# Attention by pairs of heads: V stationary in two column tiles, output transposed, meta keys beside the prompt keys

**Profile.** The page is one execution under the profiler, slowest core; times in us unless marked ns, Lnnn a source line. Parts: engine busy times, 40 slices in busy tenths (PEclk is TensorE's granted clock), DMA queues, the critical chain, the costliest instruction groups (busy, mean ns, idle before and its releaser), DMA issues.

```text
span 1569.7 us, 37723 instructions
## 1 busy us (share of the span) xinstructions
PE 1428.9 (91%) x16556; PEld 1105.5 (70%) x16556; DVE 511.2 (33%) x1033; ACT 296.2 (19%) x634; POOL 204.6 (13%) x293
## 2 busy tenths in 40 slices
PE   5899999659988999999999937999999999999996
PEld 2444444236666667677676627999999999999996
DVE  3110100165466467566364652111111111111110
ACT  5201000033322233333332200000001000000000
POOL 3100000021122022022020001111111111111101
PEclk9999999868979999999999957999999999999998
DMA  7021211331011011101010055899999999999992
GB/s 276 14 78 39 78 39 51 107 113 46 22 47 68 26 51 61 58 20 61 16 48 35 6 244 203 320 368 368 367 373 374 369 375 367 363 358 365 372 372 64
DMA packets 40463, 274.03 MB, mean 175 GB/s; under 512 B 9848, under 2 KB 13816, under 8 KB 28108
## 3 DMA queue, kind: packets, MB, share of 16 engines
q1 hardware_dynamic: 33232, 255.33, 42.6%
q0 software_dynamic: 7168, 17.84, 4.7%
HBM read 248.40 MB, written 32.05 MB: 179 GB/s over the span
## 4 chain that ended last, share of the span: by engine, by line
PE 73%; DMA 11%; DVE 8%; issue 4%; ACT 2%; POOL 0%; SPq 0%; POOLq 0%; ACTq 0%; DVEq 0%
PE psum L917 16%; PE psum L690 15%; DMA arena<-in_w 10%; PE psum L943 9%; PE psum L785 8%; PE psum L817 5%; PE psum L847 5%; PE psum L644 3%; PE psum L830 3%; PE psum L730 1%; PE psum L953 1%; PE psum L908 1%; DVE small L1688 1%; PE psum L659 1%; PE psum L771 1%
## 5 line engine op out<-in xcount | busy, mean ns | idle before, releaser
L917 PE MATMUL psum<-arena 128*64 128x96 f32 x8192 | 359.4, 247 | 10.1 <-DMA arena<-in_w 6.5
L917 PEld LDWEIGHTS psum<-arena 128*64 128x64 f32 x8192 | 347.4, 137 | 20.5 <-issue 16.9
L690 PE MATMUL psum<-arena 128*128 128x512 f32 (+1 forms) x576 | 238.3, 574 | 0.0
L690 PEld LDWEIGHTS psum<-arena 128*128 128x128 f32 x576 | 109.0, 190 | 123.6 <-issue 123.6
L943 PE MATMUL psum<-arena 128*64 128x96 f32 x4096 | 177.0, 245 | 1.5 <-issue 1.5
L943 PEld LDWEIGHTS psum<-arena 128*64 128x64 f32 x4096 | 173.0, 136 | 2.0 <-issue 2.0
L785 PE MATMUL psum<-arena 128*128 128x512 f32 x288 | 132.2, 614 | 0.8 <-ACT arena L1149 0.8
L644 PE MATMUL psum<-ident,arena 128*128 128x128 f32 (+1 forms) x468 | 76.2, 312 | 59.9 <-DVE arena L1544 27.2
L644 PEld LDWEIGHTS psum<-ident,arena 128*128 128x128 f32 (+1 forms) x468 | 62.0, 155 | 79.8 <-DVE arena L1544 28.9
L847 PE MATMUL psum<-arena 128*128 128x64 f32 (+3 forms) x848 | 110.0, 275 | 1.4 <-DVE arena L499 0.8
L1234 ACT ACTIVATE arena<-psum,slot_gate 96x1024 f32<-96x1024 f32 x32 | 35.5, 1111 | 387.4 <-PE psum L953 387.4
(11 more groups left out here) (221 smaller groups left out, 1331.7 us busy)
## 6 DMA issues: line engine op xcount, KB each, us to landing
arena<-in_w SPq DMA_DIRECT2D x96, 2048.0 KB, 18.1
arena<-in_x_rows SPq DMA_DIRECT2D x18, 512.0 KB, 5.3
z_rows<-arena SPq DMA_DIRECT2D x9, 980.0 KB, 4.6
arena<-in_w_in SPq DMA_DIRECT2D x1, 7840.0 KB, 23.4
arena<-z_rows SPq DMA_DIRECT2D x9, 768.0 KB, 5.0
out_y<-arena SPq DMA_DIRECT2D x9, 512.0 KB, 2.6
xn_rows<-arena SPq DMA_DIRECT2D x9, 512.0 KB, 3.0
arena<-in_w_out SPq DMA_DIRECT2D x1, 4096.0 KB, 17.1
```

Of the source, the lines that this page charges most:

```text
L690: ins = pe.matmul(o[:, 0:hi - lo], xT[s][:, k, :], w_in[:, k, lo:hi], start=(k == 0), stop=(k == KD - 1))
L917: ins = pe.matmul(o[c:c + CT, j * EB:(j + 1) * EB], w[:, k, j * P + c:j * P + c + CT], x[:, k, :], start=(k == 0), stop=(k == KD - 1))
```

**Old kernel.**

| quantity | value |
|---|---|
| median of 3 runs | 1568.78 us (1565.24 to 1569.75) |
| profiled execution | 1571.6 us, span 1569.7 us |
| granted TensorE clock, mean | 0.941 |
| busy over the span | PE 91%, VectorE 33%, ScalarE 19%, GpSimd 13% |
| chain that ended last | PE 73%, DMA 11%, DVE 8%, issue 4%, ACT 2% |
| PE busy, tenths, in slices 9 to 20 of 40 (353 to 824 us) | 9 9 8 8 9 9 9 9 9 9 9 9 |
| PEclk, tenths, in the same slices | 8 9 7 9 9 9 9 9 9 9 9 9 |
| DMA busy, tenths, in the same slices | 3 1 1 0 1 1 0 1 0 1 0 0 |

**Reference program.**

```python
def attend_block(q, k, v, q_cid, k_cid):
    s = jnp.einsum('bqhe,bkhe->bhqk', q, k).astype(jnp.float32) * MLA_SCALE
    visible = k_cid[None, :] <= q_cid[:, None]          # chunks of 64
    s = jnp.where(visible[None, None], s, -jnp.inf)
    p = jax.nn.softmax(s, axis=-1).astype(v.dtype)
    return jnp.einsum('bhqk,bkhe->bqhe', p, v)

def frame_layer(x, ...):
    ...
    att = attend(q, k, v, cid, jnp.concatenate([ctx_cid, cid]))
    ...                                                 # mLSTM heads give hm
    mix = jnp.concatenate([att.reshape(...), hm.reshape(...)], axis=-1)
    x = x + jnp.einsum('blm,md->bld', mix, lp['w_out'])
    x = x + moe(rms_norm(x, lp['g_ffn']), lp)
```

**Modification.**

- Two heads form a pair. For prompt tiles the values product has V of a head as stationary operand (keys by 64) and the transposed probabilities as the moving one (128 columns); the two heads write to the two halves of the PSUM partitions, their matmuls alternate, and the result comes out transposed. It runs at every second head, for the pair before; `pT` has two buffers.
- The transposes "mxa" go. The inverted sums, spread over 512 columns by VectorE, are transposed instead ("rb", four transposes), ScalarE copies them into `mixT`, and VectorE multiplies by the values there.
- The meta keys lie next to the prompt keys in `KT`, so one run of scores takes both; it is placed so that it is cut evenly at the edges of PSUM banks.
- In the sample tile two heads share the 128 partitions: the scores of the two go to the two halves, one maximum, one exponential and one set of transposes serve both; it has four units in place of eight.

```diff
+def units(n):
+    return HA // 2 if n == 0 else HA
+def unit_at(n, h):
+    return h if n else h // 2 if h % 2 == 0 else None
+def score_start(n):
+    w = key_count(n)
+    return 0 if n == 0 or w <= BANK else (BANK - w // 2 if w <= 2 * BANK else (3 * BANK - w) // 2)
...
-            def scores(n, h):
+            def scores(n, u):
...
-                q = DEC if n == 0 else P
-                blocks = key_blocks(n)
-                o = bank(0, 3)
-                last = blocks[-1]
-                runs = [(i, min(i + BANK, last[0])) for i in range(0, last[0], BANK)]
-                for lo, hi in runs:
-                    k0 = blocks[0][1] * P + lo
-                    pe.matmul(o[0:q, lo:hi], qT[n % 2][:, h, 0:q], KT[:, h, k0:k0 + hi - lo], start=True, stop=True)
-                lo, _, k0, w = last
-                pe.matmul(o[0:q, lo:lo + w], qT[n % 2][:, h, 0:q], KT[:, h, k0:k0 + w],
-                          start=True, stop=True).then_inc(s_full, 1)
+                o, w = bank(0, 3), key_count(n)
+                if n == 0:
+                    runs = [(0, BANK, key_place(0)), (BANK, 2 * BANK, key_place(NC // 2)), (2 * BANK, w, 0)]
+                    for lo, hi, k0 in runs:
+                        for i in range(2):
+                            h = 2 * u + i
+                            ins = pe.matmul(o[i * CH:(i + 1) * CH, lo:hi], qT[0][:, h, 0:DEC],
+                                            KT[:, h, k0:k0 + hi - lo], start=True, stop=True)
+                else:
+                    lo, end = score_start(n), score_start(n) + w
+                    k0 = DEC - lo
+                    while lo < end:
+                        hi = min(end, (lo // BANK + 1) * BANK)
+                        ins = pe.matmul(o[:, lo:hi], qT[n % 2][:, u, :], KT[:, u, k0 + lo:k0 + hi],
+                                        start=True, stop=True)
+                        lo = hi
+                ins.then_inc(s_full, 1)
...
-                        ins = pe.transpose(o[0:w, i * P:i * P + q], probs[0:q, lo:lo + w], ident[0:q, 0:q])
+                        ins = pe.transpose(o[0:w, i * P:(i + 1) * P], probs[:, lo:lo + w], ident[:])
...
-            def values(n, h):
+            def values(n, pair):
...
-                o = bank(4)[0:q, h * VD:(h + 1) * VD]
-                for i, (_, slot, k0, w) in enumerate(blocks):
-                    v = Vmeta[:, h * VD:(h + 1) * VD] if k0 else V[0:w, slot, h * VD:(h + 1) * VD]
-                    ins = pe.matmul(o, pT[0:w, i, 0:q], v, start=(i == 0), stop=(i == len(blocks) - 1))
+                for j, (_, slot, k0, w) in enumerate(blocks):
+                    for i in range(2):
+                        h = 2 * pair + i
+                        v = Vmeta[:, h * VD:(h + 1) * VD] if k0 else V[0:w, slot, h * VD:(h + 1) * VD]
+                        p = pT[i][0:w, j, :] if n else pT[pair % 2][0:w, j, i * DEC:(i + 1) * DEC]
+                        ins = pe.matmul(bank(4)[i * VD:(i + 1) * VD, pair * P:pair * P + q], v, p,
+                                        start=(j == 0), stop=(j == len(blocks) - 1))
                 ins.then_inc(pv_done, 1)
+            def sums_across(n):
+                pe.wait_ge(rinv_ok, n + 1)
+                o = open_bank(("rb", n))
+                for pair in range(HA // 2):
+                    ins = pe.transpose(o[:, pair * P:(pair + 1) * P], rinv[:, pair * P:(pair + 1) * P], ident[:])
+                filled(ins, ("rb", n))
...
                 if now:
                     scores(n, 0)
+                if n >= 1:
+                    sums_across(n - 1)
                 for h in range(HA):
...
-                    if now:
-                        if h:
-                            values(n, h - 1)
-                        probs_transposes(n, h)
-                        if h + 1 < HA:
-                            scores(n, h + 1)
+                    if now and unit_at(n, h) is not None:
+                        if h and h % 2 == 0:
+                            values(n, h // 2 - 1)
+                        probs_transposes(n, unit_at(n, h))
+                        if unit_at(n, h) + 1 < units(n):
+                            scores(n, unit_at(n, h) + 1)
                 for key in filler(n, HA):
                     step(key)
                 if now:
-                    values(n, HA - 1)
+                    values(n, HA // 2 - 1)
...
             def attention_out(n):
-                q = DEC if n == 0 else P
-                dve.wait_ge(s_read, 3 + (n + 1) * HA)
-                link(dve.reciprocal(rinv[0:q], rsum[0:q]))
-                dve.wait_ge(pv_done, (n + 1) * HA)
-                if n:
-                    wait_full(dve, ("mxb", n - 1))
-                TT(mix[0:q, 0:BANK].rearrange("p (h d) -> p h d", d=VD),
-                   bank(4)[0:q].rearrange("p (h d) -> p h d", d=VD), bc(rinv[0:q], [q, HA, VD]),
+                dve.wait_ge(pv_done, HA // 2 * (n + 1))
+                wait_read(dve, ("rb", n))
+                q = DEC if n == 0 else P
+                TT(mixT[:, 0:4, 0:q], mixT[:, 0:4, 0:q], bank(4).rearrange("p (a b) -> p a b", b=P)[:, :, 0:q],
                    ALU.mult).then_inc(o_read, 1)
```

More of the change, by code:

```diff
@@ L61 @@
 NOWHERE = 1.0e6
+ARENA = 51500
 def constants():
@@ L112 @@
 }
+KW = DEC + META + P * (1 + NC)
 def key_blocks(n):
@@ L118, in key_blocks, with key_count, units_to, pairs_to @@
         return [(i * P, 2 + i, 0, P) for i in range(NC)] + [(NC * P, 0, 0, DEC + META)]
-    return [(i * P, 1 + i, 0, P) for i in range(n)] + [(n * P, 0, DEC, META)]
+    return [(META + i * P, 1 + i, 0, P) for i in range(n)] + [(0, 0, DEC, META)]
+def key_count(n):
+    return NC * P + DEC + META if n == 0 else META + n * P
+def score_start(n):
[5 more added lines that the diff above has]
+    return h if n else h // 2 if h % 2 == 0 else None
+def units_to(n, u):
+    return u if n == 0 else HA // 2 + HA * (n - 1) + u
+def pairs_to(n, u):
+    return u if n == 0 else HA // 2 * n + u // 2
+def groups(n):
+    return (len(key_blocks(n)) + 3) // 4
 def cache_step(c):
@@ L133, in pe_fills @@
     for n in range(-1, NT + 1):
+        if n >= 1:
+            order += [("rb", n - 1)]
         for h in range(HA):
             order += [key for key in filler(n, h) if key[0] not in NO_BANK]
-            if 0 <= n < NT:
-                order += [("pT", n, h, g) for g in range((len(key_blocks(n)) + 3) // 4)]
+            if 0 <= n < NT and unit_at(n, h) is not None:
+                order += [("pT", n, unit_at(n, h), g) for g in range(groups(n))]
         order += [key for key in filler(n, HA) if key[0] not in NO_BANK]
@@ L158, in filler @@
     return {
-        0: [("mxa", n - 1), ("mxb", n - 1)] * old + [("gt", n), ("nm", n)] * now,
+        0: [("mxb", n - 1)] * old + [("gt", n), ("nm", n)] * now,
         1: [("o0", n - 1)] * old + [("cqT", n + 1)] * nxt,
@@ L204, in build @@
         small = sb("small", [P, 512])
-        arena = sb("arena", [P, 51400])
+        arena = sb("arena", [P, ARENA])
         class Area:
@@ L215, in __call__ @@
                 self.at += n + n % 2
-                assert self.at <= 51400, self.at
+                assert self.at <= ARENA, self.at
                 if len(shape) == 2:
@@ L224, in build @@
         A = Area()
-        KT = A(HA, SLOTS * P, parts=QK)
+        KT = A(HA, KW, parts=QK)
         V = A(SLOTS, HA * VD)
@@ L265, in build @@
         after_queries = A.at
-        probs = A(NT * P)
-        pT = A(NT, P)
-        mix = A(D)
+        probs = A(NC * P + DEC + META)
+        pT = [A(NT, P) for _ in range(2)]
+        mix = A(HM, DV)
+        rinv = sqk
         mixT = A(KD, P)
@@ L332, in build @@
         rsum = tiny(HA)
-        rinv = tiny(HA)
         ropet = tiny(2 * ROPE)
@@ L353, in build @@
         s_full, s_read = sem("scores_full"), sem("scores_read")
-        pv_done, o_read = sem("values_summed"), sem("att_read")
+        pv_done, o_read, rinv_ok = sem("values_summed"), sem("att_read"), sem("sums_inverted")
         xt_full = [sem(f"xT{i}_full") for i in range(2)]
@@ L414, in build, with key_place @@
         block = ctx.enter_context(nc.Block())
+        def key_place(m):
+            return DEC + META + P + m * P if m < NC else 0 if m == NC else DEC + META + (m - NC - 1) * P
         def wait_full(eng, key):
@@ L487, in gate_col, with take_pT @@
             return slot_gate[:, bass.ds(b, 1)]
-        def take_pT(copy, o, part, at, q, key):
+        def take_pT(copy, o, part, at, key):
+            dst, q = pT[key[2] % 2], P
             whole = [p for p in part if p[3] == P]
@@ L495, in take_pT, with wait_values @@
                 src = o[:, 0:k * P].rearrange("p (a b) -> p a b", b=P)
-                ins = copy(pT[:, at:at + k, 0:q], src[:, :, 0:q])
+                ins = copy(dst[:, at:at + k, 0:q], src[:, :, 0:q])
             if len(whole) < len(part):
                 k, w = len(whole), part[-1][3]
-                ins = copy(pT[0:w, at + k, 0:q], o[0:w, k * P:k * P + q])
```

(148 more changed lines are left out.)

**Effect.** New time over old: 0.9836, so faster.

| | before | after |
|---|---|---|
| median | 1569.26 us (1565.24 to 1571.52, 4 runs) | 1542.64 us (1541.49 to 1545.65, 4 runs) |
| ratio | | 0.9836, 95% interval 0.9811 to 0.9861 |
| span of the profiled execution | 1569.7 us | 1539.6 us |

The account below looks back on a forecast made before the run. The prediction took TensorE to bound the attention stage: 67 us of work saved, less 15 us of exposed waits and some 7 us in early tiles, net 45 us, giving 1524 us, range 1503 to 1546.

Parts of the forecast that it names:

- main mechanism: Prompt tiles' values: records 128 columns wide on half the array, halves paired and overlapping, so 82 us become about 41.
- a kernel without the overlap: Strongest opposing case: column tiles do not overlap, values stay at 82 us, about 1580 us; slower overall was given 0.05.
- The work taken away: TensorE time saved in the attention stage: prompt tiles' values, sample tile and meta columns, 67 us in sum.
- the prompt tiles' values: Value records of the eight prompt tiles: 704 at 116 ns, 82 us, become about 41; 41 us saved.
- the sample tile: Scores, transposes and values of eight heads, some 40 us, halved by two heads per pass; 20 us saved.
- the meta columns: Folded into the prompt run: two short records fewer per head, 0.1 us each for 64 heads, 6 us saved.
- the experts' products: Source of the overlap price: 96-column records at 88 ns per pair, scaled to 117 ns for 128 columns.
- the give-back: Saving lost again: 15 us of exposed maximum and exponential at the long tiles, some 7 us in early tiles.
- exposed maximum and exponential: Odd heads with little other work (5 and 7): about 2 us per long tile and place, 15 us in all.
- the early tiles: Partly bound by the norm and query chain; some 7 us of the saving lost there.

**Why the forecast's direction and main mechanism were right and its gain too large.**

The measured 1542.6 us lie inside the forecast's range of 1503 to 1546 us, near its slow end. The forecast gain was 45 us, the measured one 26.6.

- **Main cause.** The kernel became 26.6 us faster because the value products of two heads run side by side on the two halves of TensorE's array: 63 ns per record in place of 116. With the same products issued head after head a record took 125 ns and the kernel 1571.5 us, no faster than before (ratio 1.0037). So the rest of the change, taken together, brought nothing in that kernel. The forecast had priced a kernel without the overlap at about 1580 us. The Trainium skill, "TensorEngine Tiling (Array Packing)", Performance Considerations, names this exchange of stationary and moving operand with 2x column tiling when the moving side has 64 columns; the traces agree with a factor of 1.85.
- **The work taken away** was forecast as 67 us: 41 in the prompt tiles' values, 20 in the sample tile, 6 in the meta columns. The values saved 704 times 53 ns, 37 us: a pair took 126 ns, not the 117 scaled by columns from the experts' products. The sample tile's busy time fell by 18.0 us (58.4 to 40.4). The forecast halved everything there; the scores and values were halved, but the transposes of the probabilities went only from 7.1 to 6.8 us, about 5 us less than forecast (its price for them, 1.18 us per head, was read at a grant of 0.50, the one for the values at 1.00). In tile 8 the scores of a head went from 1.85 us (1.72 and 0.13 for the meta columns) to 1.77: 0.1 us per head, which over 64 heads gives the 6 us (0.1 us for each of two records, as the forecast words it, would give 13). TensorE's busy time in the whole stage fell by 58.5 us. This part held, a little large.
- **The step that failed is the give-back**, forecast as 22 us: 15 for exposed maximum and exponential at heads 5 and 7 of the long tiles, 7 in the early tiles, nothing elsewhere. TensorE's idle time in the stage rose by 31.6 us, from 37.0 to 68.6; with the 8.5 us by which busy time fell less than forecast this makes the gain about 27 in place of 45.
- **Where the give-back sits.** The exposed exponential was named rightly and priced a little high: in tiles 4 to 8 TensorE's wait for it ahead of the transposes went from 0.6 to 13.0 us. Over the stage it went from 3.2 to 14.1, which is a third of the added idle time. (The forecast took 3.1 us from maximum to transposes, read at a first head where a copy of "mxa" came in between; elsewhere it is 2.55.) The early tiles were named too, and priced low: idle time of the sample tile and tiles 1 to 3 rose by 10.2 us (16.4 to 26.6), with waits of up to 5.6 us in the sample tile for the rotation of latent and query rows. Two places were put at nothing. The mLSTM products at head 4 wait for VectorE to empty a PSUM bank: 1.4 became 7.6 us. And at the first heads the transposes wait for ScalarE and VectorE to empty a bank, 6.5 us in place of 3.8, and those of the inverted sums wait 2.1 us for the reciprocal.
- **The clock.** The forecast priced the prompt tiles' products at the higher level. After the change tiles 4 to 8 had a mean grant of 0.93, before 0.96; with levels of 1.2 and 2.4 GHz that is some 48 us at the lower level against 31 (added up from the trace). But over the whole stage it is 99 us before and after, since the sample tile (0.75 to 0.77) and tiles 1 to 3 (0.89 to 0.91) were granted more. So the clock is part of why the long tiles gained only 4.5 us, and not of the difference over the stage. One fall, at the change from tile 6 to 7, came behind short waits (columns: stretch, us, busy us of PE, PEld, DVE, ACT, POOL, granted clock, DMA share, GB/s):

```profile
733.00:737.10 4.10, 2.38 (x17) 1.91 (x16) 2.33 (x5) 2.29 (x5) 0.00 (x0) 0.92 0.02 4
737.10:740.10 3.00, 3.00 (x6) 1.37 (x5) 0.97 (x2) 1.16 (x3) 0.00 (x0) 0.54 0.00 0
```

  TensorE is busy 2.38 of 4.10 us, and the next 3 us are granted 0.54; the four score records in them take 2.92 us, at the other heads of the tile 1.53. The Trainium skill, "TensorE: Matmul & The Clock Gate", Part 1, says that the clock is set by how busy the engine has been recently; these rows agree. A fall in the kernel before, at the end of tile 6, came with no wait at all, behind 16 routing products of 36 columns (735.97) and 14 value records of 64:

```profile
732.00:739.60 7.60, 7.60 (x60) 6.78 (x58) 7.22 (x14) 3.17 (x8) 4.25 (x8) 1.00 0.01 2
739.60:743.00 3.40, 3.40 (x11) 2.29 (x11) 2.73 (x7) 0.53 (x2) 0.78 (x1) 0.50 0.00 0
```

  So waits alone do not tell when it falls. How much of the lost gain is the clock's alone no run separates.
- **The wait for the maximum was the strongest lever tried.** With the maximum cut to 192 columns the kernel after took 1517.3 us and the kernel before 1552.7 us: by medians the same change is worth 35 us there and not 27, though the intervals leave the difference uncertain. TensorE's wait for the exponential fell from 14.1 to 6.9 us after and from 3.2 to 0.9 before. Of the 24.1 us by which the stage after shrank, 10.7 are idle time and 13.4 busy time of the same instructions at a higher grant (0.94 in place of 0.91). The rotation (16.6 us) and the wait of the mLSTM products (7.9) remain in that kernel.
- **What was not the cause.** The new reciprocal over 512 columns takes 3.34 us at each tile's end. Inverting 8 sums and copying them cut 25 us of VectorE's time and 2 us of the kernel's, which is within the noise; TensorE had waited for the long one for 2.1 us in all.
- **A cure by order alone failed.** With the mLSTM products moved from head 4 to 5 and the key transposes moved ahead of the last transposes the kernel took 1554.0 us. The wait at head 5 went. The one at head 4 passed from the mLSTM products to the values behind them (values waited 14.6 us for VectorE's copies, in place of 1.0), and the tile's end was left without cover.

**What to carry to other kernels.**

When the products that stand between a step and its consumer are made faster or bunched, go through the order and compare, place by place, what is left there with the latency that it covered; the work taken away is saved only where something else still covers. Here a place with 4.4 us of other work kept its whole saving, and a place with 1 us waited 2 us. Here column tiles paid only with their instructions alternating: the same products cost 63 ns per record alternating and 125 ns in turn.

**What the runs showed of the hardware.**

VectorE's reciprocal of 128x512 float32 took 3.34 us, 6.5 ns per column, where a copy of the same shape took 0.43 us and a reciprocal of 128x8 0.19 us. A float32 value record with 64 stationary and 128 moving columns took 125 ns when the records of one head followed each other, with one half of the array in use, more than the 116 ns of the old form with 128 stationary and 64 moving columns.
